# Gated mixer: the next-to-last output product moved to the mixer's end, with three smaller changes of order

## The diff under test

Four parts. In the gated mixer the output product of the next-to-last tile gets a key 24 us later, and the last tile writes its mix in place into `uT` instead of `ymix`, so that `ymix` can be held until then; the last tile's mix runs on GpSimd alone, where VectorE took every second slice before. In the feed-forward of layer 0, the norm sums of tile 1 (of 0 to 7) are added on VectorE instead of GpSimd. In the first mixer, the scheduler assumes that the x load of tile 2 lands 8 us later. The two loads of the gated mixer's output weights are held back until two products of its first tile have run.

```diff
--- before.py
+++ after.py
@@ -714,7 +714,7 @@
         def stage_a(ph, ti, hT, hb, key_sq, key_h, adds="pool", after=()):
             l = 1 if ph else 0
             if ph or ti > 1:
-                load_x(ph, ti, key_sq - 20, after)
+                load_x(ph, ti, key_sq - 20, after, late=8.0 if ti == 2 and not ph else 0.0)
             Bn = bank("norm")
             norm_stats(lambda c: (xT[:, c, :], [xTb[c]]), Bn, inv, b_inv, key_sq, adds, 4.0 if ph else 0.0)
             q = l * 2
@@ -1168,8 +1168,9 @@
                 load(ti, key, range(4), after)
                 Bn = bank("norm")
                 eng = "dve" if ti == 0 else "pool"
-                norm_stats(lambda c: (X[:, c, :], xb[2 * c:2 * c + 2]), Bn, inv, b_inv, key + 12, eng,
-                           14.0 if ti else 0.0, 1.5 if ti else None)
+                adds = "dve" if ti == 0 or ti == 1 and l == 0 else "pool"
+                norm_stats(lambda c: (X[:, c, :], xb[2 * c:2 * c + 2]), Bn, inv, b_inv, key + 12, adds,
+                           14.0 if ti else 0.0, 1.5 if adds == "pool" else None)
                 q = 2 * l + 1
                 for c in range(8):
                     k = key + 27 + 1.4 * c
@@ -1569,7 +1570,7 @@
             win = [None] * 4
             for n, (i, home) in enumerate(((2, 12), (3, 13), (0, 14), (1, 15))):
                 win[i] = load_weight(home, "m1win%d" % i, win1_d[i], base - 24 + n)
-            wout = [load_weight((5, 4)[i], "m1wout%d" % i, wout1_d[i], base - 18 + i) for i in range(2)]
+            wout = [None, None]
             hTs = [(hT0, hT0b), (hT1, hT1b)]
             marks = []
             for ti in range(ntiles):
@@ -1586,6 +1587,9 @@
                             stop=kc == 7), [win[2 + hh][1], hb[kc]], c_mm(512)) for kc in range(8)], [B], k)
                         if n == 0:
                             marks.append(o)
+                        if ti == 0 and n in (4, 6):
+                            i = n // 2 - 2
+                            wout[i] = load_weight((5, 4)[i], "m1wout%d" % i, wout1_d[i], k, hold=[o])
                         q = n % 2
                         dve(lambda e, B=B, q=q, hh=hh: e.tensor_tensor(out=gpre[:, q, :], in0=bk(B),
                                                                        in1=bvB[:, hh * 512:(hh + 1) * 512],
@@ -1601,6 +1605,7 @@
                 k = b + 15
                 act(lambda e: e.activation(out=rs, in_=mv[:, :, 1], func=AF.Ln, bias=epsc, scale=1.0),
                     b_mv + [b_eps], [b_rs], k, 0.3, T_EXP)
+                ym, yb = (uT, ub) if ti + 1 == ntiles else (ymix, ymb)
                 act(lambda e: e.activation(out=rs, in_=rs, func=AF.Exp, scale=-0.5), [b_rs], [b_rs], k, 0.2, T_EXP)
                 dve(lambda e: e.scalar_tensor_tensor(out=nb_, in0=mv[:, :, 0], scalar=-1.0, in1=rs, op0=ALU.mult,
                                                      op1=ALU.mult), b_mv + [b_rs], [b_nb], k, 0.17)
@@ -1628,17 +1633,17 @@
                         in0=bk(B).rearrange("p (g t) -> p g t", t=128), scalar=vc(V_LNG, ec),
                         in1=RB[:, ec, :].unsqueeze(1).to_broadcast([128, 4, 128]), op0=ALU.mult, op1=ALU.add),
                         [B, b_vcol, b_RB], [t1b[q]], k, c_dve(512, 1, 1))
-                    two = ti + 1 == ntiles and ec % 2
-                    G.add("dve" if two else "pool", lambda e, ec=ec, q=q: e.tensor_tensor(
-                        out=ymix[:, ec, :], in0=t1[:, q, :], in1=uT[:, ec, :], op=ALU.mult), [t1b[q], ub[ec]], [ymb[ec]],
+                    two = False
+                    G.add("dve" if two else "pool", lambda e, ec=ec, q=q, ym=ym: e.tensor_tensor(
+                        out=ym[:, ec, :], in0=t1[:, q, :], in1=uT[:, ec, :], op=ALU.mult), [t1b[q], ub[ec]], [yb[ec]],
                           k, c_dve(512) if two else c_pool2(512))
                 for c in range(8):
-                    k = b + T1 + 6 + 1.75 * c
+                    k = b + T1 + (30 if ti + 2 == ntiles else 6) + 1.75 * c
                     B = bank("main")
                     wv, wb = wout[c // 4]
-                    pe([(lambda e, kk=kk, c=c, B=B, wv=wv: e.matmul(
-                        bk(B), wv[:, kk, (c % 4) * 128:(c % 4) * 128 + 128], ymix[:, kk, :], start=kk == 0,
-                        stop=kk == 7), [wb, ymb[kk]], c_mm(512)) for kk in range(8)], [B], k)
+                    pe([(lambda e, kk=kk, c=c, B=B, wv=wv, ym=ym: e.matmul(
+                        bk(B), wv[:, kk, (c % 4) * 128:(c % 4) * 128 + 128], ym[:, kk, :], start=kk == 0,
+                        stop=kk == 7), [wb, yb[kk]], c_mm(512)) for kk in range(8)], [B], k)
                     residual(3, ti, c, B, 1, 2, k)
             return marks
```

## The program it belongs to

```python
def spatial_gating_mixer(z, ln_g, ln_b, w_s, b_s):
    u, v = jnp.split(z, 2, axis=-1)
    v = layernorm(v, ln_g, ln_b)
    vc = v.reshape(bsz, s // 128, 128, 4, 256)
    mixed = jnp.einsum('gts,bnsgd->bntgd', w_s * mask, vc) + b_s.T[None, None, :, :, None]
    return u * mixed.reshape(bsz, s, e)

# x: (8, 4096, 1024)
for layer in range(2):
    h = rmsnorm(x, norm_mix_g[layer]) * (1.0 + sc1) + sh1
    if layer == 0:
        ...        # short convolution and HGRN2 recurrence, w_in0 and w_out0
    else:
        z = jax.nn.gelu(h @ w_in1 + b_in1)
        y = spatial_gating_mixer(z, gm_ln_g, gm_ln_b, gm_ws, gm_bs) @ w_out1
    x = x + g1 * y
    h = rmsnorm(x, norm_ffn_g[layer]) * (1.0 + sc2) + sh2
    x = x + g2 * (jnp.square(jax.nn.relu(h @ w_ff1[layer])) @ w_ff2[layer])
return rmsnorm(x, final_g)
```

## Baseline

| | |
|---|---|
| time, median of 3 runs | 2672.01 us (2668.89 to 2953.2) |
| profiled execution: time, span of its slowest core | 2666.36 us, 2664.8 us |
| spans of the cores | 2655.8 to 2664.8 us |
| TensorE busy | 2563.7 us (96%) |
| VectorE, ScalarE, GpSimd busy | 1872.8 us (70%), 1486.2 us (56%), 853.9 us (32%) |
| granted TensorE clock, mean | 0.991 to 0.994 |

### One profiled run, no edit

How to read it: one execution, slowest core, us unless ns; L and a number is a source line. 1 busy time by engine, 2 the same in 40 slices (tenths; PEclk the granted TensorE clock), 3 DMA queues, 4 the chain that set the end, 5 groups by cost and what they waited for, 6 DMA issues and landing times.

```text
span 2664.8 us, 53173 instructions; the slowest of 8 cores (2655.8 to 2664.8 us)
## 1 busy us (share of the span) xinstructions
PE 2563.7 (96%) x18204; PEld 1684.9 (63%) x18204; DVE 1872.8 (70%) x3391; ACT 1486.2 (56%) x2477; POOL 853.9 (32%) x952
## 2 busy tenths in 40 slices
PE   3999999999999999999999999998999999999998
PEld 1444454445666666788887444444766666788887
DVE  3577777777655666887887677776655656787887
ACT  4777777784545553343434676644545553545544
POOL 4555555542533440000002354412434440112111
PEclk9999999999999999999999999999999999999999
DMA  9844444449366348754538666553254336332431
GB/s 191 149 139 112 112 112 109 103 98 199 89 148 147 101 120 149 179 132 131 146 108 171 179 180 190 146 156 110 87 144 134 96 116 152 92 118 80 134 106 64
DMA packets 126426, 348.34 MB, mean 131 GB/s; under 512 B 13904, under 2 KB 16464, under 8 KB 115280
## 3 DMA queue, kind: packets, MB, share of 16 engines
q1 hardware_dynamic: 106464, 265.77, 32.9%
q0 software_dynamic: 19152, 78.65, 18.1%
q10 hardware_dynamic: 544, 0.52, 0.1%
HBM read 301.90 MB, written 117.44 MB: 157 GB/s over the span
## 4 chain that ended last, share of the span: by engine, by line
PE 79%; DMA 7%; POOL 4%; issue 3%; ACT 3%; DVE 3%; SPq 0%; DVEq 0%; ACTq 0%; POOLq 0%
PE ps L750 25%; PE ps L1328 14%; PE ps L1371 14%; PE ps L1233 10%; PE ps L1639 4%; PE ps L1584 3%; PE ps L1018 3%; POOL sb_arena L699 2%; DMA sb_arena<-xs 2%; PE ps L1193 2%; DMA xs<-sb_arena 2%; PE ps L991 2%; DMA sb_arena<-w_in 1%; DMA sb_arena<-x 1%; DMA sb_arena<-w_ff 1%
## 5 line engine op out<-in xcount | busy, mean ns | idle before, releaser
L750 PE MATMUL ps<-sb_arena 128*128 128x512 bf16 x4096 | 923.0, 381 | 6.5 <-DMA sb_arena<-w_in 6.5
L750 PEld LDWEIGHTS ps<-sb_arena 128*128 128x128 bf16 x4096 | 396.2, 98 | 463.8 <-issue 13.7
L699 POOL TENSOR_TENSOR sb_arena<-sb_arena 128x512 f32<-128x512 f32 (+1 forms) x259 | 357.1, 1379 | 795.9 <-ACT sb_arena L696 772.0
L1328 PE MATMUL ps<-sb_arena 128*128 128x256 bf16 x3584 | 402.9, 274 | 5.4 <-DVE sb_arena L1213 5.3
L1371 PE MATMUL ps<-sb_arena 128*128 128x256 bf16 x3584 | 398.6, 273 | 4.7 <-DVE sb_arena L1378 4.7
L1328 PEld LDWEIGHTS ps<-sb_arena 128*128 128x128 bf16 x3584 | 351.7, 98 | 57.3 <-issue 8.1
L1371 PEld LDWEIGHTS ps<-sb_arena 128*128 128x128 bf16 x3584 | 350.4, 98 | 46.8 <-issue 5.7
L1233 PE MATMUL ps<-sb_arena 128*128 128x256 bf16 x3136 | 351.9, 272 | 2.1 <-DVE sb_arena L1248 1.6
L1207 ACT ACTIVATE sb_arena<-ps 128x512 f32<-128x512 f32 x288 | 170.7, 594 | 292.8 <-PE ps L750 211.3
L1233 PEld LDWEIGHTS ps<-sb_arena 128*128 128x128 bf16 x3136 | 304.9, 98 | 43.3 <-issue 8.0
L1340 DVE SCALAR_TENSOR_TENSOR sb_arena<-ps,sb_arena 128x256 f32<-128x256 f32 x640 | 261.1, 474 | 87.3 <-PE ps L1328 86.2
(11 more groups left out here) (152 smaller groups left out, 3066.8 us busy)
## 6 DMA issues: line engine op xcount, KB each, us to landing
xs<-sb_arena SPq DMA_DIRECT2D x320, 256.0 KB, 4.5
sb_arena<-xs SPq DMA_DIRECT2D x160, 512.0 KB, 6.5
sb_arena<-w_ff POOLq DMA_DIRECT2D x32, 1024.0 KB, 12.9
sb_arena<-ada_w POOLq DMA_DIRECT2D x72, 256.0 KB, 4.9
sb_arena<-x SPq DMA_DIRECT2D x64, 256.0 KB, 3.9
hs<-sb_arena SPq DMA_DIRECT2D x16, 1024.0 KB, 12.8
sb_arena<-hs SPq DMA_DIRECT2D x16, 1024.0 KB, 5.2
sb_arena<-xs SPq DMA_DIRECT2D x64, 256.0 KB, 4.6
```

Source lines behind the costliest of these rows:

```text
L699: G.add(adds, lambda e, c=c, to=to: e.tensor_tensor(out=to, in0=dst, in1=tmp[:, c % 2, :], op=ALU.add), [b_dst, tmpb[c % 2]], [b_to], key, ...
L750: parts = [(lambda e, kc=kc: e.matmul(bk(B), w[:, kc, col0:col0 + 128], hT[:, kc, :], start=kc == 0, stop=kc == 7), [wb, hb[kc]], c_mm(512 ...
L1328: parts.append((lambda e, m=m, fc=fc, h=h, r=r: e.matmul(bk(Bm)[:, h * H:(h + 1) * H], w[:, fc, m * 128:(m + 1) * 128], r, start=h == 0 an ...
```

## Forecast, written ahead of the run

The prediction took TensorE, busy 96% of the span, as the bound, so only its idle time and lost clock could be won. Terms of 8, 3 and 2 us sum to 13 us, from some 2670 to 2657 us, range 2647 to 2669 us.

## Timing with the edit

Change in run time: -0.62%.

The changed kernel takes 2657.51 us (median of 8 runs), the kernel before 2672.78 us in the same comparison: a ratio of 0.9938 with a 95% interval from 0.9917 to 0.9959, so 0.6% faster. One die of the chip runs at a lower granted clock in some executions, whatever the kernel. Beside the ratios, spans are therefore compared on dies on which all four cores show a clock of 0.985 or more; the number, called the span on undisturbed dies, is the median, over such dies, of the median span of a die's four cores. It is 2649.2 us for the changed kernel (15 dies), and 2663.1 us for the kernel before in the experiments (57 dies), 13.9 us less.

The account below looks back on a forecast made before the run.

Parts of the forecast that it names:

- The forecast's step that GpSimd alone forms the last mix in about 12 us: Gated mixer's end: last mix on GpSimd alone, about eight times 1.5 us, 12 us, covered by the moved product.
- The term for the hole: Gated mixer's end: moved product, about 14 us, fills 9.2 us of TensorE idle; 8 us expected, 1 to 2 clock.
- The term for the norm sums: Feed-forward's second tile: TensorE held 4.26 us behind GpSimd additions; VectorE would finish sooner, though in line with others: 3 us.
- The term for the late load: Mixer's third tile, x load: later place wins perhaps half of TensorE's lost 3.4 us; 2 us together with weight loads.
- The term for the weight loads: Gated mixer's two weight loads: a later place wins little of TensorE's lost 3.7 us; 2 us together with late load.
- The way to the other side that the prediction named: Feed-forward and first mixer: reshuffled order makes VectorE, 70% busy, delay evictions, costing more than the hole gives; about 2678 us.

## Afterwards

### Why the prediction was right, and where its terms were off

**The main cause is the hole at the gated mixer's end, and it alone.** At the end of the gated mixer TensorE had no other work while the last mix was formed; the moved product fills this time. The change made the kernel 15 us faster by the slowest core (2672.8 to 2657.5, ratio 0.9938) and 13.9 us by the median span of dies whose four cores all show a clock of 0.985 or more (2663.1 to 2649.2). By the same spans, the end of the gated mixer changed alone gives 15.7 us (2647.4), and everything else alone gives nothing (2663.2, ratio 1.0002). With half of the product moved the spans fell by 6.4 us, a rough number from few dies; with the mix rearranged and no product moved, the end of the mixer kept its 26.5 us. So the gain is not the freed VectorE but independent work for TensorE while the last mix is formed. Not tried was the moved product with VectorE still forming every second slice of the mix, so whether the mix had to go to GpSimd is open.

**The time and the sign were right; the split was not.** The forecast was 13 us, as 8 us from the hole, 3 us from the norm sums and 2 us from the late load and the weight loads. Measured, the hole gives all of it and the other terms nothing. The forecast of 2657 us met the measured 2657.5 us because two errors of about 5 us cancelled, the hole put too low and the rest too high. That the sum came so close is luck; that the gain is TensorE's idle time at the mixer's end is not. The forecast's step that GpSimd alone forms the last mix in about 12 us, covered by the moved product, held: it took 11.0 us (1790.0 to 1801.1 us) with no wait of TensorE.

**The term for the hole was too small.** It read 9.2 us of idle time from the busy row and expected 8 us back, 1 to 2 us of clock among them. The timeline of before shows a cost of 12.5 us on that core, 26.5 us for 64 matmuls that take 14.0 in a stream: 9.24 of idle time and 3.3 us in lone and slow matmuls that count as busy. (By the spans it is 15.7 us; where the other 3 us lie is not shown.) A matmul of 512 columns that runs alone takes 0.38 us in the trace, where the ends of matmuls are modelled, and in a stream one ends every 0.218 us; after the longest wait, of 2.62 us, it takes 0.58 us, and the granted clock of the stretch is 0.75 on average between the levels of 2.4 and 1.2 GHz. A busy share hides both. The Trainium skill, page "TensorE: Matmul & The Clock Gate", section "Single matmul latency", gives (398 + N) / 2.4 ns for a lone matmul of N columns at the higher level, by which an estimate for 512 columns is 379 ns; the rows agree with 0.38 us.

**The term for the norm sums failed at the step from the wait to the end.** It took 3 us from a wait of 4.26 us behind GpSimd's additions, since VectorE would finish them sooner. VectorE does: with only the sums moved, the time from the first square to the norm matmul falls from 15.0 to 12.2 us (medians of six cores). But TensorE's wait there grows, from 2.5 to 4.35 us (medians of the same cores; 4.26 us was the longest of before), with no gain in time (ratio 1.0011): the order is made ahead of time, the assumed shorter sums pull the norm matmul forward by 32 matmuls, about 3.5 us, and TensorE waits at the earlier place. In the changed kernel the wait is 2.04 us, but with all three small parts and without the mixer's end the time did not move either (ratio 1.0002). In the kernel before, the chain behind this wait also begins only when an x load lands (657.2 us on the core with 4.26 us), which no faster addition moves.

**The term for the late load counted a local gain that is given back in the same stage.** It expected about half of the 3.4 us that TensorE lost in the stretch from 100 to 120 us. There TensorE gains 3.2 us, but later in the first mixer it loses more. Busy time by stretch, core 3, before and then after (TensorE's matmuls, weight loads, VectorE, ScalarE, GpSimd, then the clock and the DMA share and GB/s):

```profile
60.00:160.00 100.00, 90.86 (x609) 44.76 (x610) 64.21 (x103) 78.73 (x124) 56.41 (x81) 0.93 0.75 156
160.00:400.00 240.00, 236.97 (x1536) 117.44 (x1534) 180.22 (x274) 189.93 (x303) 131.41 (x197) 1.00 0.42 113
400.00:640.00 240.00, 238.04 (x1500) 117.23 (x1500) 174.40 (x273) 180.33 (x289) 110.04 (x181) 1.00 0.51 120
```
```profile
60.00:160.00 100.00, 95.26 (x657) 47.84 (x658) 70.46 (x111) 81.90 (x129) 58.69 (x79) 0.97 0.80 167
160.00:400.00 240.00, 237.98 (x1525) 117.86 (x1524) 177.64 (x270) 195.56 (x308) 133.17 (x202) 1.00 0.40 108
400.00:640.00 240.00, 232.33 (x1456) 113.52 (x1455) 173.56 (x266) 188.05 (x288) 108.21 (x174) 0.99 0.52 121
```

4.4 us are won up to 160 us and 5.7 us lost after 400 us, and on this core the feed-forward's second product begins at 655.3 us instead of 653.5. With only the norm sums moved, the last stretch keeps its 238.2 us, so the loss comes with the late load or the held weight loads; of these only the late load acts in this stage, but neither was run alone. From 400 to 650 us TensorE's waits grow from 1.6 to 7.5 us: behind VectorE from 0.5 to 4.0 us (2.8 us of it one wait for an eviction), behind ScalarE from 0.8 to 2.7, behind GpSimd from 0.3 to 0.8. ScalarE, whose order is new too, changes its function table more often in this stage; whether that has a share in the loss was not tried by itself. The table loads of the stage, core 3, before and then after:

```profile
L412 ACT ACT_TABLE_LOAD  x89: 1283/1283/1283, 3.6 to 632.1; - x89
```
```profile
L412 ACT ACT_TABLE_LOAD  x103: 1283/1283/1283, 3.2 to 627.9; - x103
```

14 more loads of 1.28 us are 18 us of ScalarE in a stage where it is busy for 77% of the time (449 of the 580 us of the three rows before). The Trainium skill, page "ScalarE: Activation LUTs", section "What ACT_TABLE_LOAD costs", states 1283 ns for one load; the rows agree. It adds a drain of about as much for a switch, which no run here separates.

**The term for the weight loads was rightly small, and is nothing.** It expected little of the 3.7 us that TensorE lost at the start of the gated mixer. That start stays as interrupted as before (from 1480 to 1500 us 15.23 busy of 20 us, where it was 16.30), with the waits at other instructions.

**The way to the other side that the prediction named** was that in the reshuffled order VectorE delays evictions in the feed-forward and the first mixer, which costs more than the hole gives. It did happen in kind: in the first mixer TensorE's waits behind VectorE grow by 3.5 us, and with all parts but the end of the mixer changed, gains of 2 to 4 us in single stretches summed to no change. It was not large enough to turn the sign.

### What to carry to other kernels

At the end of a software-pipelined stage, where the last tile has no successor to fill its dependent chain, keep back one independent piece of work of the bottleneck engine, as long as the chain, and give it the buffer it needs to wait. Price such a hole from the timeline as its full length minus its work at stream pace, not as the idle time alone: here 12.5 us against 9.2. Where a scheduler fixes the order ahead of time, a shortened wait in the middle of a stage is a gain only if the stage's end moves; compare the start of the next stage, not the stretch. And read a wait on all cores before pricing it: the one priced here, 4.26 us, was the longest of six with a median of 2.5 us.

### What was not expected of the hardware

In the kernel before, with eight waits of 0.43 to 2.62 us and single matmuls between them (9.24 us of idle time), TensorE's granted clock was 0.75 in the 20 us around them. With the last mix on GpSimd alone and no product moved, the waits were shorter (7.63 us in all, each at most 1.72 us), and it fell further, to 0.66; the first slow matmul, of 0.58 us, came 3.9 us after the last spatial matmul there, and 5.8 us after it before:

```profile
1800.00:1820.00 20.00, 12.37 (x57) 4.81 (x56) 17.27 (x20) 9.69 (x12) 11.76 (x8) 0.66 0.23 68
```

So with less idle time the end did not come sooner: from the last spatial matmul to the end of the product both took 26.5 us.
